# VectorE adds the squares of x from eight slices to two ahead of the product with ones

### What does this kernel compute?

```python
def _rmsnorm(x, w):
    xf = x.astype(jnp.float32)
    xf = xf * lax.rsqrt(jnp.mean(xf * xf, axis=-1, keepdims=True) + RMS_EPS)
    return (xf * w.astype(jnp.float32)).astype(x.dtype)

def _layer(x, norm_w, w_in, q_gain, k_gain, sinks, w_branch, w_out, rel_bias):
    xn = _rmsnorm(x, norm_w)
    proj = jnp.einsum('bld,dp->blp', xn, w_in)
...
```

### What does the change do?

VectorE gets a function `add_squares(c)`: once all four square instructions of chunk c are done, it adds slices 4 to 7 to slices 0 to 3 (2048 columns), and then slices 2 and 3 to slices 0 and 1 (1024 columns), in place and in bf16. `sumsq` waits for the second add and multiplies two slices in place of eight. On VectorE's program the add of chunk 0 comes ahead of `norm_x(0)`, that of chunk 1 ahead of the four `keys_out(0, ...)`, that of chunk 2 ahead of the four `keys_out(1, ...)`, that of chunk 3 behind `window_values(1)`, and that of a later chunk c+2 at the end of the pass for chunk c.

```diff
+        sqa_rdy, sqs_rdy = T.sem("sqa_rdy"), T.sem("sqs_rdy")
...
             def sumsq(c):
                 n = ntok[c]
-                e.wait_ge(sq_rdy, 4 * (c + 1))
+                e.wait_ge(sqs_rdy, c + 1)
                 if c >= 1:
                     e.wait_ge(rl_rdy, c)
-                mm_group(e, psr[:, 0:n], [(ones, sqv[:, kc, 0:n]) for kc in range(8)]).then_inc(psr_rdy, 1)
+                mm_group(e, psr[:, 0:n], [(ones, sqv[:, kc, 0:n]) for kc in range(2)]).then_inc(psr_rdy, 1)
...
+            def add_squares(c):
+                n = ntok[c]
+                e.wait_ge(sq_rdy, 4 * (c + 1))
+                e.tensor_tensor(out=sqv[:, 0:4, 0:n], in0=sqv[:, 0:4, 0:n], in1=sqv[:, 4:8, 0:n], op=ALU.add).then_inc(sqa_rdy, 1)
+                e.wait_ge(sqa_rdy, c + 1)
+                e.tensor_tensor(out=sqv[:, 0:2, 0:n], in0=sqv[:, 0:2, 0:n], in1=sqv[:, 2:4, 0:n], op=ALU.add).then_inc(sqs_rdy, 1)
...
+            add_squares(0)
             norm_x(0, range(8))
+            add_squares(1)
             for pp in range(4):
                 keys_out(0, pp)
             norm_x(1, range(8))
+            add_squares(2)
             for pp in range(4):
                 keys_out(1, pp)
             norm_x(2, range(8))
...
                     window_values(1)
+                    add_squares(3)
                     continue
...
                         q_last(c // 4 - 1, i - 1)
+                if c + 2 < NC:
+                    add_squares(c + 2)
```

### What did one profiled run look like?

One profiled execution on the slowest core, in us unless ns is written; L12 is line 12 of the kernel. 1 busy time (PEld: TensorE's weight loads), 2 busy tenths in 40 slices (PEclk: granted clock), 3 DMA queues, 4 the chain that ended last, 5 costly groups with the idle time before them and its releaser, 6 DMA issues.

```text
span 1810.0 us, 38617 instructions; the slowest of 8 cores (1795.4 to 1810.0 us)
## 1 busy us (share of the span) xinstructions
PE 1662.2 (92%) x14006; PEld 739.9 (41%) x14192; DVE 529.7 (29%) x790; ACT 1398.6 (77%) x1681; POOL 403.0 (22%) x557
## 2 busy tenths in 40 slices
PE   3799999999999989899999999999999999999998
PEld 1344444443444334334334344344333343434445
DVE  2356666655000020223214132132023141313212
ACT  1455656544333698998999999999999999999993
POOL 2223233223443130012112021021001030213132
PEclk9899999999999888999999999999999999999999
DMA  8745555324664383365568475676426475758696
GB/s 178 229 140 156 159 158 157 102 83 82 119 117 95 99 172 118 112 166 101 161 164 172 114 166 116 160 177 147 127 82 143 116 164 149 147 147 134 159 204 116
DMA packets 264628, 253.88 MB, mean 140 GB/s; under 512 B 132896, under 2 KB 223136, under 8 KB 264320
## 3 DMA queue, kind: packets, MB, share of 16 engines
q0 software_dynamic: 138800, 94.14, 29.7%
q1 hardware_dynamic: 124928, 156.98, 29.3%
q10 hardware_dynamic: 720, 0.29, 0.1%
HBM read 241.13 MB, written 42.21 MB: 157 GB/s over the span
## 4 chain that ended last, share of the span: by engine, by line
PE 53%; ACT 27%; issue 13%; DMA 5%; DVE 1%; POOL 0%; ACTq 0%; POOLq 0%; DVEq 0%; SPq 0%
PE ps L83 23%; ACT b_LW L1441 18%; PE b_Z L1097 9%; PE b_Z L1175 6%; ACT b_LW L1434 6%; PE b_Z L1131 4%; PE b_Z L1186 3%; PE b_Z L1195 3%; DMA xs<-hT 3%; PE psr L83 1%; PE b_Z L1140 1%; PE b_Z L1102 1%; DMA out<-f_xt 1%; DMA Wk<-w_in 1%; PE lg L339 1%
## 5 line engine op out<-in xcount | busy, mean ns | idle before, releaser
L1434 ACT ACTIVATE b_LW<-b_Z 128x1024 bf16<-128x1024 f32 (+1 forms) x592 | 542.5, 984 | 36.6 <-PE b_Z L1097 19.6
L1441 ACT ACTIVATE b_LW<-b_Z 128x1024 bf16<-128x1024 f32 (+1 forms) x592 | 522.2, 975 | 14.9 <-PE b_Z L1140 14.6
L1097 PE MATMUL b_Z<-b_QT,b_KT 64*128 64x256 bf16 (+1 forms) x4736 | 414.9, 272 | 64.7 <-ACT b_LW L1434 31.7
L1097 PEld LDWEIGHTS b_Z<-b_QT,b_KT 64*128 64x128 bf16 x4736 | 161.4, 95 | 353.3 <-issue 344.1
L1140 PE MATMUL b_Z<-b_LW,b_cb 128*128 128x512 bf16 (+1 forms) x1101 | 282.5, 371 | 9.2 <-issue 6.4
L1364 DVE CAST b_CS<-b_Z 128x512 bf16<-128x512 f32 (+1 forms) x127 | 79.2, 624 | 450.7 <-PE b_Z L1131 450.7
L83 PE MATMUL ps<-xwo,wt 128*128 128x512 bf16 x877 | 196.7, 381 | 4.6 <-ACT fo L693 2.8
L1033 POOL TENSOR_TENSOR f_mg<-f_m 128x512 bf16<-128x512 f32 (+1 forms) x40 | 41.8, 1049 | 594.1 <-DVE f_m L1331 594.1
L1175 PE MATMUL b_Z<-b_LW,b_V 128*64 128x256 bf16 (+1 forms) x2296 | 155.2, 277 | 2.3 <-ACT b_LW L1441 1.9
L1140 PEld LDWEIGHTS b_Z<-b_LW,b_cb 128*128 128x128 bf16 x1184 | 92.4, 98 | 127.1 <-issue 59.6
L1366 DVE TENSOR_TENSOR b_CS<-b_Z,b_base 128x512 bf16<-128x512 f32 x152 | 104.9, 690 | 126.3 <-PE b_Z L1131 126.3
(11 more groups left out here) (107 smaller groups left out, 1432.9 us busy)
## 6 DMA issues: line engine op xcount, KB each, us to landing
b_KT<-kt_d SPq DMA_DIRECT2D x138, 512.0 KB, 4.4
b_V<-v_d SPq DMA_DIRECT2D x67, 512.0 KB, 4.9
xs<-hT SPq DMA_DIRECT2D x15, 2048.0 KB, 10.0
f_wr<-w_br POOLq DMA_DIRECT2D x37, 256.0 KB, 7.0
v_d<-vo POOLq DMA_DIRECT2D x65, 128.0 KB, 2.8
kt_d<-kto POOLq DMA_DIRECT2D x64, 128.0 KB, 2.0
g_d<-fo POOLq DMA_DIRECT2D x64, 128.0 KB, 2.1
f_wr<-w_out POOLq DMA_DIRECT2D x32, 256.0 KB, 6.7
```

What stands on the lines that cost most here:

```text
L1097: ins = e.matmul(z[:, c0 + lo:c0 + 256], lhsT=KT[rh * 64:(rh + 1) * 64, sl, pp * 512 + j * 128:pp * 512 + (j + 1) * 128], rhs=QT[rh * 64:( ...
L1434: e.activation(out=cols(LW[:, s % RS, x * 1024:(x + 1) * 1024], 2, half), in_=cols(first_pass_bank(x), 2, half), func=AF.Softplus).then_in ...
L1441: e.activation(out=cols(LW[:, s % RS, x * 1024:(x + 1) * 1024], 2, half), in_=cols(second_pass_banks(s)[:, x * 1024:(x + 1) * 1024], 2, ha ...
```

### How fast was the old version?

| | |
|---|---|
| median of 3 runs | 1811.74 us (1809.7 to 1812.03) |
| profiled execution | 1811.5 us, span of its slowest core 1810.0 us |
| TensorE busy | 1662.2 us, 92% |
| ScalarE busy | 1398.6 us, 77% |
| VectorE busy | 529.7 us, 29% |
| GpSimd busy | 403.0 us, 22% |
| 120 to 360 us: TensorE, VectorE busy | 230.9 us, 150.9 us of 240 |

### What did the forecast say?

TensorE was taken to bound the first phase. The start's loss of 8 us, plus 5 at later boundaries, minus 1.5 at three earlier ones, gave about +11: 1823 us, between 1814 and 1833.

### What happened to the run time?

Run time went up by 1.2%.

The changed kernel takes 1834.35 us (median) against 1811.88 us, slower by a ratio of 1.0119 (1.0104 to 1.0134), some 21.6 us. The forecast was 1823 us, 1814 to 1833.

The account below looks back on a forecast made before the run.

Parts of the forecast that it names:

- The start: Chunk 1's key evictions stand behind adds waiting for x; chunk 2's sum comes at 63.5 us instead of 54.39: +8 us.
- The price of an add: VectorE's bf16 adds cost by bytes, not columns: those of 2048 and 1024 columns together 1.9 us, not about 3.5.
- the later boundaries: Adds end after TensorE wants them: about eight boundaries lose 0.4 us each, three with a query projection 0.5 more; together +5.
- The three earlier boundaries: Three boundaries ahead of the later ones win about 1.5 us in all from the shorter sum.
- The gain if the adds cost nothing: Two matmuls instead of eight per sum of squares save TensorE 1.29 us each, 20.6 us over 16 chunks.
- hidden adds: Start's loss absorbed in later x waits, adds ahead of TensorE at most boundaries: about 1797 us; chance of faster 0.07.

### Why was the prediction wrong in size?

The direction, slower, was right. The size was not: the loss of 21.6 us is twice the 11 us forecast, and the median, 1834.35 us, lies just above the range that ended at 1833.

**Main cause of the slowdown.** TensorE wanted the sum of squares before VectorE could deliver the adds. At the start, VectorE's in-order program put the adds of a chunk whose x had not come ahead of the key evictions that TensorE needed: TensorE was idle for 8.53 us. At the later boundaries it waited 25.5 us for the second add on one core, 13 times, more than the 16.8 us (13 times 1.29) that six matmuls had held it there. With the first adds put behind the evictions alone the ratio fell from 1.0119 to 1.0067; with the sum taken one key group later alone it fell to 1.0058; with both it was 1.0015 (0.9999 to 1.0031). VectorE makes the same adds in all of these, so it was their place, and not the time that they take on VectorE, that made the kernel slower than before. Even so placed they took up the whole gain of the fewer matmuls, as without any adds the ratio is 0.9932.

**The start: +8 us forecast, 7.2 measured** (mean over the cores, by the root of chunk 2). On one core the sum was forecast for 63.5 us and came at 63.93. The mechanism held: two key groups and three value groups behind an eviction that the adds held up. That the number came so near is partly luck, as two errors cancel. The squares were ready 1.2 us earlier than reckoned, so TensorE went on at 53.75 us instead of 54.9; but behind its wait the first key group took 3.3 us instead of 1.72, at a granted clock of 0.51, the lower level (53.75 to 57 us), and the five groups 10.2 us instead of 8.6.

**The price of an add.** It was reckoned by bytes, 1.22 us for 2048 bf16 columns and 0.69 for 1024, and the medians are just that (1216 and 693 ns). The boundary where the adds are not stretched held too: 0.4 us of loss forecast, 0.29 measured at the sum (a wait of 1.58 plus 0.43 of matmuls, against 1.72), and 0.44 in the period from one root to the next.

**The failed step: the later boundaries, +5 us forecast and 13.9 measured from chunk 4 on.** The forecast took eight boundaries at 0.4 us each and put three with a query projection at 0.5 more; it reckoned every add at the length that it has alone, and the clock as unchanged. Three terms make the 13.9 (the first of the twelve boundaries, which the forecast counts among its earlier ones, adds only 0.1). Taking for each of the twelve stretches the fastest core, where the clock stayed up, they are 10.3 us longer; the other 3.6 are chunks with part of their time at the lower clock, 1.5 us each, which no core had in this stage before. Within the 10.3, adds stretched by GpSimd's work account for 5.3 on the core that was read: the two plain boundaries without a stretched add grew by 0.44 us each, the six with one of 1.44 us or more by 1.1 to 1.4, and the three with a query projection by 0.7 to 0.8. The 5.0 left are what the forecast had as its whole term. So, by this reckoning, the wait for the adds was sized well, and the forecast left out two things that come with it:

- Adds beside GpSimd's work took up to 1.67 us instead of 0.69. With that work moved behind the first key store of the chunk, no add was stretched. The Trainium skill (SBUF — State Buffer, "Who interferes with whom") says that a VectorE instruction with two SBUF inputs contends with a GpSimd instruction that reads SBUF, and that the second one to issue is blocked. The trace agrees that they contend, with an add of 1.67 us beside a copy of 1.05; that the later one is blocked it does not bear out here, since this add's record begins 0.06 us before the copy's. The kernel before had shown the conflict, in a timeline that was read for the forecast, on a product with two SBUF inputs that takes 0.48 us alone:

```profile
217.40 0.91 POOL L259 DMA_DIRECT2D wt<-w_in  x1 [0.33 <-issue]
217.54 2.10 DVE L470 SCALAR_TENSOR_TENSOR KH<-u,gt,ex 128x256 bf16<-128x256 f32 x1 [0.48 <-ACT ex L625]
218.30 1.05 POOL L285 COPY xwo<-xw 128x1024 bf16<-128x1024 bf16 x1
```

- With TensorE's new waits came a lower granted clock in one chunk or more on every core (0.92 in one, 1.00 in the next with the same work). Neither the kernel with the sum one key group later nor the one without adds shows such a chunk behind chunk 4. That the waits bring it on is argued from these traces and not shown: no run changed the clock alone, and the chunk at 1.00 came behind a wait of 2.26 us, the one at 0.92 behind one of 1.96.

**The three earlier boundaries, -1.5 us forecast.** The forecast gave no row for this term. From the root of chunk 2 to that of chunk 4, over two of them, the time grew by 0.8 us instead, and by 0.1 over the third. One of these adds fell upon a copy by GpSimd and took 2.22 us instead of 1.22.

**The gain if the adds cost nothing, 20.6 us.** With the adds left out and two of the eight matmuls kept, the kernel was only 12.3 us faster than before (0.9932). Up to the root of chunk 4 it gained 1.8 us. Of the twelve boundaries behind it most plain ones gave back 1.2 to 1.3 us, but at the three with a query projection TensorE waits for ScalarE and VectorE as well, and they gained 0.2 to 0.9 us. So the time of about 1797 us that the forecast named for hidden adds would have been the very best case.

**What stays open.** Moving GpSimd's copy and weight load behind the first key store took the stretch from the adds, but gave no time that can be told apart (1.0108 against 1.0119). From the root of chunk 4 to that of chunk 16 it gave back some 4 us, not 5.3: the copy then fell upon the norm's products, a pair of which took up to 2.52 us instead of 1.40. What the move would be worth where it meets nothing was not tried, nor was the weight load parted from the copy.

### What carries over to other kernels?

Work taken off the bounding engine and given to an idler one is paid at its place in the second engine's program: look up when that engine is free and when the first wants the result, and move the consumer back by that much. Never put an instruction that waits for a load ahead of evictions on an in-order engine. Before adding instructions with two SBUF inputs to VectorE, look in the trace for ones that are already stretched beside GpSimd's work.

### What was not expected of the hardware?

A bf16 add of 1024 columns on VectorE took 0.69 us alone, 1.67 us beside a GpSimd copy of 1.05 us, and 1.44 us beside a weight load issued by GpSimd that a copy followed. The issue of a store by GpSimd (`ob_d`, 0.76 us), which began 0.43 us before the end of an add of 2048 columns, did not stretch it: 1.22 us. And waits of about 2 us on a TensorE that was busy otherwise went with chunks at a granted clock of 0.92 and 0.95, 1.5 us longer each, though not every such wait did.
